# A loop over two of three groups written out as straight code

**Profile.** The page is one execution under the profiler, slowest core; times in us unless marked ns, Lnnn a source line. Parts: engine busy times, 40 slices in busy tenths (PEclk is TensorE's granted clock), DMA queues, the critical chain, the costliest instruction groups (busy, mean ns, idle before and its releaser), DMA issues.

```text
span 1629.7 us, 24842 instructions
## 1 busy us (share of the span) xinstructions
PE 1571.6 (96%) x9679; PEld 1467.7 (90%) x9679; DVE 896.3 (55%) x1302; ACT 578.5 (35%) x1118; POOL 437.2 (27%) x186
## 2 busy tenths in 40 slices
PE   7999999999999899999999999999999999999997
PEld 5989899999997698989999999779898999999975
DVE  5667987721237356878782222745687868222213
ACT  5355443322123334555332212342455533222212
POOL 1321122332323232212223322423222222333320
PEclk9999999999999999999999999999999999999999
DMA  4211111122243321111112223433111111221231
GB/s 170 86 58 43 43 56 43 52 81 76 65 169 103 129 85 52 43 43 52 43 56 84 72 65 112 160 115 110 53 43 40 56 43 56 78 78 66 65 136 71
DMA packets 44856, 124.35 MB, mean 76 GB/s; under 512 B 6209, under 2 KB 17217, under 8 KB 44737
## 3 DMA queue, kind: packets, MB, share of 16 engines
q1 hardware_dynamic: 39408, 120.35, 23.2%
q10 hardware_dynamic: 5328, 2.37, 0.5%
HBM read 111.69 MB, written 11.01 MB: 75 GB/s over the span
## 4 chain that ended last, share of the span: by engine, by line
PE 87%; DVE 9%; issue 2%; ACT 1%; DMA 0%; DVEq 0%; ACTq 0%
PE bank L984 22%; PE bank L986 22%; PE bank L985 22%; PE bank L1185 4%; PE bank L1186 4%; PE bank L1187 4%; DVE rs L936 2%; PE bank L1156 1%; PE bank L1082 1%; PE bank L1138 1%; PE bank L1100 1%; PE bank L1114 1%; PE bank L1152 1%; PE bank L1124 1%; PE bank L1091 1%
## 5 line engine op out<-in xcount | busy, mean ns | idle before, releaser
L441 POOL TENSOR_TENSOR w_lo<-w_raw,w_hi 128x1024 fp32r<-128x1024 f32 x174 | 423.0, 2433 | 1152.5 <-ACT w_hi L473 1152.5
L984 PE MATMUL bank<-x_hi,w_hi 128*128 128x320 f32 (+1 forms) x2016 | 660.9, 328 | 10.1 <-issue 6.2
L986 PE MATMUL bank<-x_hi,w_lo 128*128 128x320 f32 (+1 forms) x2016 | 651.5, 323 | 0.0
L985 PE MATMUL bank<-x_lo,w_hi 128*128 128x320 f32 (+1 forms) x2016 | 651.1, 323 | 0.0
L984 PEld LDWEIGHTS bank<-x_hi,w_hi 128*128 128x128 f32 x2016 | 380.6, 189 | 19.0 <-issue 9.0
L985 PEld LDWEIGHTS bank<-x_lo,w_hi 128*128 128x128 f32 x2016 | 380.9, 189 | 0.1
L986 PEld LDWEIGHTS bank<-x_hi,w_lo 128*128 128x128 f32 x2016 | 380.3, 189 | 0.0
L473 ACT ACTIVATE w_hi<-w_raw 128x1024 fp32r<-128x1024 f32 x174 | 182.8, 1054 | 163.8 <-DMA w_raw<-in_w 157.2
L946 DVE TENSOR_TENSOR sig_a<-sig_a,bank 128x320 f32<-128x320 f32 (+1 forms) x48 | 25.0, 522 | 344.3 <-PE bank L986 344.3
L1185 PE MATMUL bank<-w_hi,m_hi 128*128 128x512 f32 (+1 forms) x288 | 116.2, 404 | 3.9 <-issue 3.7
L1187 PE MATMUL bank<-w_hi,m_lo 128*128 128x512 f32 (+1 forms) x288 | 113.9, 395 | 0.0
(11 more groups left out here) (169 smaller groups left out, 2034.8 us busy)
## 6 DMA issues: line engine op xcount, KB each, us to landing
w_raw<-in_w SPq DMA_DIRECT2D x174, 512.0 KB, 3.6
res<-in_x SPq DMA_DIRECT2D x15, 512.0 KB, 7.5
out_y<-res SPq DMA_DIRECT2D x15, 512.0 KB, 3.8
x_raw<-in_x_t SPq DMA_DIRECT2D x12, 384.0 KB, 7.1
x_raw<-in_x_t SPq DMA_DIRECT2D x12, 320.0 KB, 4.6
cos<-in_rope_cos SPq DMA_DIRECT2D x3, 352.0 KB, 3.8
sin<-in_rope_sin SPq DMA_DIRECT2D x3, 352.0 KB, 5.0
out_state_first<-s_first ACTq DMA_DIRECT2D x12, 64.0 KB, 3.3
```

What stands on the lines that cost most here:

```text
L441: pool.tensor_tensor(w_lo[s][:], w_raw[s][:], w_hi[s][:].bitcast(F32), ALU.subtract).then_inc(w_split, 1)
L984: pe.matmul(out, w_h, m_h, start=first, stop=False)
L985: pe.matmul(out, w_h, m_l, start=False, stop=False)
L986: return pe.matmul(out, w_l, m_h, start=False, stop=last_of_bank)
```

**Starting point.**

| | before |
|---|---|
| median of 3 runs | 1633.92 us (1633.89 to 1634.69) |
| the profiled execution's own time | 1631.52 us |
| its span | 1629.7 us |
| instructions in the span | 24842 |
| TensorE matmul busy | 1571.6 us (96%), x9679 |
| VectorE busy | 896.3 us (55%) |
| ScalarE busy | 578.5 us (35%) |
| GpSimd busy | 437.2 us (27%) |
| mean granted TensorE clock | 0.992 |
| DMA queues that fetch instructions | 80 packets, 1.31 MB and 40 packets, 0.32 MB |
| share of the chain that ended last | PE 87%, DVE 9%, issue 2%, ACT 1% |

**Computes.**

```python
p = rms_norm(x, norm_g) @ w_in            # one projection, cut into ten column ranges
aq, ak, av, ag, bq, bfg, bi, bg, ma, mb = split_projection(p)
# mixer A: attention over a window of two chunks, partial rotary, a sink per head
s = einsum(q, k) * ATTN_SCALE; p = softmax(concat([s, sink]))[..., :-1]; attn_o = p @ v
# mixer B: gated linear recurrence, chunk by chunk
S_new = exp(last) * S + einsum(k_end, v);  rec_o = scores @ v + q_dec @ S
# merge, output projection, residual; then a final rms_norm
merged = sigmoid(ma) * (attn_o*silu(ag) @ w_ba) + sigmoid(mb) * (rn*silu(bg) @ w_bb)
y = rms_norm(x + merged @ w_o, final_gain)
```

**Modification.** The helper that runs an engine's body over the groups no longer makes a loop on the engine; the program is emitted three times, with g a number in each.

```diff
     def groups(eng, body):
 
-        with eng.Fori(0, GROUPS - 1) as g:
-            body(g, False)
-        body(GROUPS - 1, True)
+        for g in range(GROUPS):
+            body(g, g == GROUPS - 1)
```

**Predicted.** TensorE, busy for 96% of the span, was taken to set the time. 5.2 + 1.7 + 0.3 - 1.0 = 6.2 us less than 1633.9 gave 1627.7 us, between 1625.2 and 1630.6 us.

**Outcome.** Run time stayed within half a per cent, down by 0.42%.

The changed kernel takes 1627.98 us (median of 6 runs, 1627.02 to 1628.53) against 1634.70 us for the kernel before beside it (6 runs, 1633.89 to 1636.13). The ratio is 0.9958, with a 95% interval of 0.9945 to 0.9971: 0.42% faster, or 6.7 us.

The account below looks back on a forecast made before the run.

Parts of the forecast that it names:

- Straight code was to make the first border like the second: Between groups 0 and 1, TensorE's 5.71 us standstill becomes like the second border's 0.49 us: 5.2 us less.
- The doubt whether straight code would have to fetch the same code with the same delay: First border: nothing of 5.71 us returns; with groups 0 and 1 at lower clock, 1638.1 us; chance of slower 0.02.
- The jump was to cost a second time through the low clock: Group 1's first stretch, at clock 0.97 against 1.00, lasts 63.0 us against 61.3 us in group 2: 1.7 us more.
- Constant waits were to give 0.3 us: At the second border, constant waits in place of register waits may give 0.3 us.
- A longer wait for the rotated query was to bring the low clock: Groups 0 and 1 may inherit group 2's slower second stretch, 2.1 us each, one chance in four each: 1.0 us more.

**Why the prediction was right, and which of its steps were not.**

The main cause of the outcome, 6.7 us less, is TensorE's one jump back between groups 0 and 1. It made TensorE stand for 5.71 us with its operands ready, and now it stands for 0.26 us. With the jump alone taken out and every register wait of the engines kept, the kernel took 1628.2 us against 1634.4 us, 6.2 us less, where the whole change took 1627.05 us beside it. With TensorE alone written out the ratio was 0.9957, as for the whole change (0.9958); with all engines but TensorE written out it was 1.0005.

- **Straight code was to make the first border like the second, 5.2 us less.** Right. It measured 5.71 - 0.26 = 5.45 us. The doubt whether straight code would have to fetch the same code with the same delay is settled: it has no such gap at either border. With the loop kept and only the option `hint_back_edge` added, the gap went from 5.71 to 1.09 us. That the standing still is a wait for instructions is inferred: each of the three gaps of 3.87 to 5.71 us holds one packet of the instruction queue q8, which otherwise brings one in about 20 us, and none of the gaps of 0.26 to 1.09 us at a border holds one. No run here times a branch by itself. The standstill at this jump is 5.3 and 5.7 us in two kernels.
- **The jump was to cost a second time through the low clock, 1.7 us.** Right. The first stretch of group 1 went from 63.0 us at 0.97 to 61.1 us at 1.00. The lower clock began while TensorE stood, 0.80 from 555 to 556 us and 0.50 behind it, and held on to the first matmuls of the group, up to 1.00 again from 563 us. Such a stretch, in which the granted clock falls from 1.00 to 0.50, is called a spell here; summed over windows of 1 us it costs 1.7 us of TensorE's work, or twice that where two follow one another.
- **Constant waits were to give 0.3 us.** Mis-sized. The term was put at the second border alone, without a row for its size (that border went from 0.49 to 0.26 us), but the waits are spread over groups 0 and 1; group 2 had constants already. With low clock taken out, group 1 takes 527.8 to 528.0 us with register waits on all engines, and 526.4 to 526.5 us with constants: 1.5 us. Group 0, up to the border, takes about 2.1 us less by the same reckoning, group 2 some 0.3 us.
- **A longer wait for the rotated query was to bring the low clock, with one chance in four for each of groups 0 and 1, 1.0 us in all.** This step failed, in its mechanism and in its size. The wait in the straight group was not longer but shorter, 2.17 us against 2.34 and 2.37 us: the longest of the three waits had been ascribed to the slow group, which the earlier trace rows does not show. And groups 0 and 1 both took on the spell behind this wait, in both traces of the changed kernel, 3.4 us in all. The same traces have spells at two places doubled that no term stood for (183 and 1244 us, behind a longer wait for VectorE, 3.37 us at both), another 3.4 us; the spell at the jump is gone. So there are 8 spells of 1.7 us after and 5 before, 5.1 us more.

The last two errors have opposite signs. The spans of the profiled runs are 1629.7 us before and 1625.2 us after. Less the spells (5 and 8 times 1.7 us) 1621.2 us and 1611.6 us remain, so between these two traces the change takes 9.6 us out, 5.45 us at the border and some 4 us in the rest, and 5.1 us come back as low clock. That leaves 4.5 us, while the medians differ by 6.7 us: the traced run of the kernel before, 1631.52 us at a granted clock of 0.992, was quicker than all six timed ones (1633.89 to 1636.13 us). Its usual runs lose more to low clock, so in the medians less than 5.1 us came back; how much was not measured. The forecast of 6.2 us less came near 6.7 us through a larger gain and a larger loss than it named, and that they met so closely is partly luck.

That the spells behind the wait for the rotated queries come from standing still was shown by filling this wait with twelve matmuls that nobody reads: the spells behind it were gone in all three groups of the trace, and the kernel took 1621.7 us (4 runs). What was not found is why the same wait of 2.17 us is followed by a spell in one kernel and not in another; with TensorE alone written out it was followed by one in group 2 only. In the runs here the low clock as a whole varied: the kernel before ran from 1630.4 to 1636.5 us in 25 runs, with mean granted clocks from 0.992 to 0.988. Yet the two traces of the changed kernel have their spells at the same places.

Also open is how much each single register wait costs; a kernel with the jump and constant waits on TensorE was not tried.

**What to carry to other kernels.**

- A loop can cost the engine that sets the end a standstill at its jump back, here 5.7 us for the one jump, and low clock on top, 1.7 us here. Look in the timeline at the first matmul of the second pass: idle time put to issue there is the price, and the last pass, if it is written out behind the loop, shows what it would be without. Only the engine on the path needed writing out here.
- When a change moves the time by a few microseconds, sum the lost clock of both traces before explaining the rest: between the two traces here 5.1 us of low clock hid half of a gain of 9.6 us. And look where the traced run lies among the others: here the one of the kernel before was 3.2 us quicker than the median.
- A wait on TensorE in mid-group may cost nearly as much again in low clock, here 1.7 us behind one of 2.17 us; giving the engine matmuls to do in it, even useless ones, was worth 5.1 to 6.3 us here.

**What was not expected of the hardware.**

- The option `hint_back_edge` took 4.6 us from the jump and put 3.87 us at the loop's exit, three matmuls behind it, so that a loop of two passes gained nothing (1636.7 us against 1633.7 us).
- With register waits and no jump the mean granted clock was 0.993 in three of five runs (0.990 and 0.991 in the others), with constant waits it was 0.989 in the first six runs and 0.989 to 0.991 in five more. Faster waits left the time nearly where it was, 1.2 us lower.
